# A bidirectional recurrence's inverse levels with joint products of 128 columns, D and the output's state part in one product, the values' part summed in D's bank

### What is the reference?

```python
def _rwkv7_scan(r, w, k, v, z, b):
    # S_t = S_{t-1}(diag(w_t) + z_t b_t^T) + v_t k_t^T, y_t = S_t r_t; (T, G, H, dh) float32, G = 2 directions
    def step(S, inp):
        r_t, w_t, k_t, v_t, z_t, b_t = inp
        s_z = jnp.einsum('ghvk,ghk->ghv', S, z_t)
        S = S * w_t[:, :, None, :] + s_z[..., None] * b_t[:, :, None, :] + v_t[..., None] * k_t[:, :, None, :]
        return S, jnp.einsum('ghvk,ghk->ghv', S, r_t)
    _, y = lax.scan(step, jnp.zeros((G, H, dh, dh), jnp.float32), (r, w, k, v, z, b))
    return y
```

### Which lines change?

- The inverse, its transpose and H lie side by side for each head (`XX`: X^T, H, X^T, X), and for levels 2 to 4 one product of the pair H and X^T with itself, 64 rows by 128 columns, makes both X and X^T. Half of its result is not used. ScalarE moves partitions 0 to 63 of the results (`rows(0)`), VectorE the others (`rows(1)`).
- Level products of all levels above the first go from one half of the partitions to the other; before, they used all four combinations.
- z and r lie side by side for each chunk, so D and Y's state part are one product with 128 columns of weights, in one bank.
- The values' part of D, made and moved ahead of level 1 before (W), is summed in D's bank in the scan. W and its step of the solve are gone.
- U goes to one bank and is made on two quarters. D is moved by VectorE and ScalarE, half each.

```diff
+    def kinds(self, s, d, a, f, h):
+
+        both = self.zr[d][self.rows(a), f, self.index(s, d, h)].rearrange("p (k t) -> p k t", k=2)
+        return both if h else both[:, ::-1]
+
+    def first_kind(self, s, d, a, f, h):
+        return self.zr[d][self.rows(a), f, self.index(s, d, h), (1 - h) * CHUNK:(2 - h) * CHUNK]
 
     def level_products(self, pe, s, lv, d):
-        XT, N, nc = self.XT[s % 2], self.N, self.nc
+        XX, N, nc = self.XX[s % 2], self.N, self.nc
         if lv == 1:
+            pe.wait_ge(self.xcut.sem, self.xcut.at(s + 1))
             if d == 0:
-                pe.wait_ge(self.xcut.sem, self.xcut.at(s + 1))
                 pe.wait_ge(self.bkmoved.sem, self.bkmoved.at(2 * s + 1))
-            else:
-                pe.wait_ge(self.wmoved.sem, self.wmoved.at(2 * s + 2))
         else:
             pe.wait_ge(self.xm.sem, self.xm.at(self.level(s, lv - 1, d)))
+            pe.wait_ge(self.xv.sem, self.xv.at(self.vlevel(s, lv - 1, d)))
         pe.wait_ge(self.picked.sem, self.picked.at(5 * s + lv))
-        order = self.BANKED[lv]
-        for i in range(len(order[0])):
+        for hd in range(4):
             for h in range(2):
-                for g in range(2 if order[1] else 1):
-                    hd = order[g][i]
-                    to = self.rows(h ^ g)
-                    last = nc.tensor.matmul(self.pr.bank[2 * d + g][to, i * CHUNK:(i + 1) * CHUNK], N[self.rows(h), lv % 2, 4 * d + hd],
-                                            XT[self.rows(h), d, 1, self.slot_of(lv, 1, hd)], start=True, stop=True)
+                to = self.rows(h if lv == 1 else 1 - h)
+                last = nc.tensor.matmul(self.pr.bank[2 * d][to, hd * CHUNK:(hd + 1) * CHUNK], N[self.rows(h), lv % 2, 4 * d + hd],
+                                        XX[self.rows(h), d, hd, 3], start=True, stop=True)
         last.then_inc(self.hs.sem, 1)
 
     def inverse_products(self, pe, s, lv, d):
-        XT, H, nc = self.XT[s % 2], self.H, self.nc
+        XX, nc, bank = self.XX[s % 2], self.nc, self.pr.bank
         pe.wait_ge(self.hm.sem, self.hm.at(self.level(s, lv, d)))
         if lv == 1:
             pe.wait_ge(self.seeded.sem, self.seeded.at(s + 1))
             if d == 0:
                 pe.wait_ge(self.bkmoved.sem, self.bkmoved.at(2 * s + 2))
-        order = self.BANKED[lv]
-        made = order[0] + order[1]
-        if lv < 5:
-            for i in range(len(order[0])):
-                for h in range(2):
-                    for g in range(2 if order[1] else 1):
-                        hd = order[g][i]
-                        r, at = self.rows(h ^ g), 2 * P + i * CHUNK
-                        nc.tensor.matmul(self.pr.bank[2 * d + g][self.rows(h), at:at + CHUNK], XT[r, d, 0, self.slot_of(lv, 0, hd)], H[r, d, made.index(hd)],
-                                         start=True, stop=True)
-        for i in range(2):
+        for hd in range(4):
             for h in range(2):
-                for g in range(2):
-                    hd = self.TURNED[lv][g][i]
-                    r, to, at = self.rows(h ^ self.SWAPPED[lv][hd]), self.rows(h ^ self.SWAPPED[lv + 1][hd]), P + i * CHUNK
-                    last = nc.tensor.matmul(self.pr.bank[2 * d + g][to, at:at + CHUNK], H[r, d, made.index(hd)], XT[r, d, 0, self.slot_of(lv, 0, hd)],
-                                            start=True, stop=True)
+                here, there, col = self.rows(h), self.rows(1 - h), slice(hd * CHUNK, (hd + 1) * CHUNK)
+                if lv == 1:
+                    H, XT = XX[here, d, hd, 1], XX[here, d, hd, 2]
+                    nc.tensor.matmul(bank[2 * d][here, RW_WIDTH + hd * CHUNK:RW_WIDTH + (hd + 1) * CHUNK], XT, H, start=True, stop=True)
+                    last = nc.tensor.matmul(bank[2 * d + 1][there, col], H, XT, start=True, stop=True)
+                elif lv < 5:
+                    both = XX[there, d, hd, h:h + 2].rearrange("p q t -> p (q t)")
+                    last = nc.tensor.matmul(bank[2 * d + h][:, hd * P:(hd + 1) * P], both, both, start=True, stop=True)
+                else:
+                    last = nc.tensor.matmul(bank[2 * d + 1][there, col], XX[there, d, hd, 1], XX[there, d, hd, 2 * h], start=True, stop=True)
         last.then_inc(self.xs.sem, 1)
 
...
                                                 self.bm[d][rows[a], f, tok], start=True, stop=True)
         last.then_inc(self.xpair.sem, 1)
-        yield
-
-        pe.wait_ge(self.xcut.sem, self.xcut.at(s + 1))
-        for d in range(2):
-            for f in range(2):
-                for h in range(2):
-                    for a in range(2):
-                        hd, at = 2 * f + a, RW_WIDTH + self.half(d, h) * P + f * CHUNK
-                        last = nc.tensor.matmul(B[2 + a][rows[h ^ a], at:at + CHUNK], A[rows[h], 4 * d + hd, 2],
-                                                self.vtok[rows[h], self.tile(s)[d], hd * HD:(hd + 1) * HD], start=True, stop=True)
-        last.then_inc(self.wsum.sem, 1)
         yield
 
...
             for d in range(2):
                 dve.wait_ge(self.hs.sem, self.hs.at(self.level(s, lv, d)))
-                made = B[2 * d][:, 0:RW_WIDTH].rearrange("p (g n) -> p g n", g=2) if lv == 1 else self.banks(2 * d, 0, P)
-                nc.vector.tensor_tensor(self.H[:, d].rearrange("p (g i) t -> p g i t", g=2), halves(made), eye, ALU.add).then_inc(self.hm.sem, 1)
+                nc.vector.tensor_tensor(XX[:, d, :, 1], self.four(B[2 * d][:, 0:RW_WIDTH]), eye, ALU.add).then_inc(self.hm.sem, 1)
             yield
+            if lv < 5:
+                for d in range(2):
+                    dve.wait_ge(self.xs.sem, self.xs.at(self.level(s, lv, d)))
+                    if lv == 1:
+                        dst = XX[:, d, :, 0::2].rearrange("p j q t -> p q j t")
+                        last = nc.vector.tensor_copy(dst, self.four(B[2 * d + 1][:, 0:RW_WIDTH]).unsqueeze(1).to_broadcast([P, 2, 4, CHUNK]))
+                    else:
+                        src = self.pr.psum_pair(self.rows(1), 2 * d * GROUP, (2 * d + 1) * GROUP, 4, P, CHUNK)
+                        last = nc.vector.tensor_copy(XX[self.rows(1), d, :, 0::3].rearrange("p j q t -> p q j t"), src)
+                    last.then_inc(self.xv.sem, 1)
             yield
+
+    def four(self, x):
...
-        if s >= 2:
-            act.wait_ge(self.dmoved.sem, self.dmoved.at(2 * (s - 1)))
-        act.wait_ge(self.wsum.sem, self.wsum.at(s + 1))
-        for a in range(2):
-            nc.scalar.activation(self.W[s % 2][:, :, a], B[2 + a][:, RW_WIDTH:2 * RW_WIDTH].rearrange("p (c n) -> p c n", c=2), ACT.Copy).then_inc(self.wmoved.sem, 1)
-        yield
         for lv in range(1, 6):
             yield
             for d in range(2):
                 act.wait_ge(self.xs.sem, self.xs.at(self.level(s, lv, d)))
-                parts = XT[:, d].rearrange("p q (g i) t -> p g q (i t)", g=2)
-                if lv in (1, 5):
-                    last = nc.scalar.activation(parts[:, :, 0], self.banks(2 * d, P, 2 * P), ACT.Copy)
                 if lv == 1:
-                    last = nc.scalar.activation(XT[:, d, 1].rearrange("p h t -> p (h t)"), B[2 * d][:, RW_WIDTH:2 * RW_WIDTH], ACT.Copy)
-                if 1 < lv < 5:
-                    last = nc.scalar.activation(parts, self.banks(2 * d, P, 3 * P).rearrange("p g (q n) -> p g q n", q=2), ACT.Copy)
+                    last = nc.scalar.activation(XX[:, d, :, 3], self.four(B[2 * d][:, RW_WIDTH:2 * RW_WIDTH]), ACT.Copy)
+                elif lv < 5:
+                    src = self.pr.psum_pair(self.rows(0), (2 * d + 1) * GROUP + CHUNK, 2 * d * GROUP + CHUNK, 4, P, CHUNK)
+                    last = nc.scalar.activation(XX[self.rows(0), d, :, 2:4].rearrange("p j q t -> p q j t"), src, ACT.Copy)
+                else:
...
     def scan_pe(self, pe, s):
-        nc, A, XT, btok = self.nc, self.A[s % 2], self.XT[s % 2], self.btok[s % 2]
-        E, Y = self.pr.bank[4:6], self.pr.bank[6:8]
-        tile, out, rows = self.tile(s), self.out(s), self.rows
-        col = lambda hd: slice(hd * HD, (hd + 1) * HD)
+        nc, A, XX, btok, rows = self.nc, self.A[s % 2], self.XX[s % 2], self.btok[s % 2], self.rows
+        E, U = self.pr.bank[4:6], self.pr.bank[6]
+        tile, out = self.tile(s), self.out(s)
+        col = lambda i: slice(i * HD, (i + 1) * HD)
         pe.wait_ge(self.xm.sem, self.xm.at(10 * (s + 1)))
         for c in range(2):
             n = 2 * s + c
             hf = [self.half(d, c) for d in range(2)]
+            m = n - 2 * self.first_out
+            if out and m:
+                pe.wait_ge(self.ymoved.sem, self.ymoved.at(m))
+            for f in range(2):
+                for g in (1, 0):
+                    for d in range(2):
+                        a = hf[d] ^ g
+                        last = nc.tensor.matmul(E[a][rows(1 - hf[d]), col(2 * d + f)], A[rows(hf[d]), 4 * d + 2 * f + a, 2], self.vtok[rows(hf[d]), tile[d], col(2 * f + a)],
```

(98 more changed lines are left out.)

43 lines of the change are left out of this document (20 added, 23 removed).

### Where does the old version spend its time?

How to read it: one execution, slowest core, us unless ns; L and a number is a source line. 1 busy time by engine, 2 the same in 40 slices (tenths; PEclk the granted TensorE clock), 3 DMA queues, 4 the chain that set the end, 5 groups by cost and what they waited for, 6 DMA issues and landing times. The chain is left out here.

```text
span 2609.4 us, 55071 instructions
## 1 busy us (share of the span) xinstructions
PE 2508.4 (96%) x24405; PEld 1601.8 (61%) x24405; DVE 1081.1 (41%) x2172; ACT 406.7 (16%) x929; POOL 181.1 (7%) x193
## 2 busy tenths in 40 slices
PE   8999999999997799999999998899999999999998
PEld 6658988864556578887487556754343443434534
DVE  3684467225775456785833675431001010010102
ACT  1320100112353320000002434220000000000000
POOL 1000000000003101211100003120000000000000
PEclk9999999999999999999999999999999999999999
DMA  9445466522220123443743240389999999999996
GB/s 332 154 163 176 140 221 226 177 81 97 97 58 4 35 65 129 145 145 108 244 161 127 83 122 4 135 334 369 417 412 414 416 409 417 409 412 416 409 417 274
DMA packets 189501, 584.10 MB, mean 224 GB/s; under 512 B 26000, under 2 KB 41100, under 8 KB 172890
## 3 DMA queue, kind: packets, MB, share of 16 engines
q1 hardware_dynamic: 162899, 511.16, 52.0%
q0 software_dynamic: 16016, 59.04, 6.3%
q10 hardware_dynamic: 10359, 10.47, 1.3%
HBM read 570.89 MB, written 9.76 MB: 223 GB/s over the span
## 5 line engine op out<-in xcount | busy, mean ns | idle before, releaser
L3298 PE MATMUL bank<-work 128*32 128x512 f32 (+1 forms) x4608 | 437.7, 539 | 1.9 <-DMA work<-in_moe_w_up 1.6
L1315 PE MATMUL bank<-normed,weight_ring 128*128 128x256 f32 (+2 forms) x1760 | 362.6, 367 | 5.0 <-PEq L2827 2.2
L1315 PEld LDWEIGHTS bank<-normed,weight_ring 128*128 128x128 f32 x1760 | 308.6, 191 | 56.0 <-issue 16.7
L3298 PEld LDWEIGHTS bank<-work 128*32 128x32 f32 x4608 | 150.3, 110 | 283.8 <-issue 277.2
L1315 PE MATMUL bank<-work,weight_ring 128*128 128x256 f32 (+2 forms) x1104 | 281.9, 415 | 4.4 <-PEq L3021 2.2
L750 PE MATMUL bank<-normed,weight_ring 128*128 128x256 f32 (+1 forms) x832 | 266.2, 480 | 0.0
L1315 PEld LDWEIGHTS bank<-work,weight_ring 128*128 128x128 f32 x1104 | 208.1, 191 | 74.7 <-issue 52.2
L256 DVE SCALAR_TENSOR_TENSOR work<-work,small 128x512 f32<-128x512 f32 x336 | 239.6, 755 | 17.8 <-DMA work<-in_mod_w 11.0
L3517 DVE TENSOR_TENSOR work<-bank,work 128x512 f32<-128x512 f32 (+1 forms) x48 | 27.0, 618 | 511.0 <-PE bank L3298 511.0
L750 PEld LDWEIGHTS bank<-normed,weight_ring 128*128 128x128 f32 x832 | 158.8, 192 | 106.1 <-issue 94.1
L3312 PE MATMUL bank<-work 128*32 128x256 f32 x3072 | 167.6, 379 | 0.1
(11 more groups left out here) (391 smaller groups left out, 2398.2 us busy)
## 6 DMA issues: line engine op xcount, KB each, us to landing
work<-in_moe_w_gate SPq DMA_DIRECT2D x64, 1024.0 KB, 20.0
work<-in_moe_w_down SPq DMA_DIRECT2D x64, 1024.0 KB, 15.0
work<-in_mod_w POOLq DMA_DIRECT2D x48, 1024.0 KB, 5.6
work<-in_moe_w_up SPq DMA_DIRECT2D x64, 768.0 KB, 14.9
weight_ring<-in_w_in SPq DMA_DIRECT2D x40, 1024.0 KB, 5.5
weight_ring<-in_moe_w_up SPq DMA_DIRECT2D x32, 1024.0 KB, 22.9
work<-in_moe_w_up SPq DMA_DIRECT2D x32, 1024.0 KB, 22.4
weight_ring<-in_moe_w_down SPq DMA_DIRECT2D x32, 1024.0 KB, 18.4
```

Of the source, the lines that this page charges most:

```text
L1315: last = nc.tensor.matmul(self.banks(gi)[j][:, to], w[:, k, j * P:(j + 1) * P], a, start=k0 + k == 0, stop=k0 + k == final)
L3298: last = nc.tensor.matmul(self.bank[3 * up + a][g * R:(g + 1) * R, 0:n].rearrange("p (b j) -> p b j", j=R), xg[:, a, k], w[:, g], start=k ...
```

### How fast was the old version?

| | value |
|---|---|
| time, median of 3 runs | 2605.03 us (2602.59 to 2607.51) |
| profiled execution: time, span | 2611.27 us, 2609.4 us |
| TensorE busy | 2508.4 us (96%), 24405 matmul instructions |
| VectorE, ScalarE, GpSimd busy | 1081.1, 406.7, 181.1 us |
| mean granted TensorE clock | 0.991 |
| first recurrence, first pair product (L454) to the last output move (L693) or output product | 782.2 us to about 897 us |
| second recurrence, the same | 1572.7 us to about 1673 us |

### Faster or slower?

Change in run time: +1.1%.

The changed kernel took 2634.8 us (median of 4, 2632.57 to 2635.24) against 2605.61 us: ratio 1.0111, 95% interval [1.0094, 1.0129], slower beyond the noise. The forecast, 2609.5 us and a range to 2621, missed it.

A forecast was written before the change was run, and what follows sets the result against it. It took both the chain and TensorE's issue time in the two recurrences to count: +0.6 us in each of eight stages and about 0.5 us in each last scan, +5 to +6 us, gave 2609.5 us, range 2597 to 2621.

The forecast's parts named there:

- Net +0.6 us in each of eight stages: Each stage of the two recurrences: the front's gain against the longer levels 2 to 5, net 0.6 us longer.
- About 0.5 us in each last scan: The last scan of each recurrence, beyond the eight stages: about 0.5 us longer.
- the joint D and Y product: In the scan: saves about the 0.2 us that the scan's products on two quarters add.
- The joint inverse products: In the levels: 16 products of 64x128 on two quarters need about 0.86 us, where 32 small ones needed 0.46.
- the level products on two quarters: Levels 2 to 5: 16 instructions take 0.46 us of issue against 0.23 on four quarters.
- Less a little for fewer instructions to fetch: Over the whole kernel: a small unsized saving, taken off the added +5 to +6 us.
- -1.2 to -1.5 us: Front of a stage: levels begin about 1.1 us earlier without the value products; level 1 saves about 0.3 us more.
- The second move on VectorE: In the levels: VectorE takes a second move of some 616 ns besides 423 ns for its own addition.

The follow-up runs named there:

- another run with this order: The kernel before with the changed kernel's order of steps and level products of levels 2 to 5 issued two quarters at a time: 2609.06 us, 1.0021.
- two other variants: The kernel before with the changed kernel's order in stages 1 to 3 only (1.0000), or level products two quarters at a time in its own order (0.9996).

### Why was the prediction wrong?

**Main cause.** The kernel lost 29 us (1.11%), because TensorE's work in the recurrences grew by more than its waits shrank: 207.0 us busy for 166.7, waits of 29.2 us for 47.4. The largest part that is shown on the changed kernel itself is the wide products. With both kinds cut into their useful 64x64 blocks, and Y's state part made later, it was at 1.0063 of the kernel before instead of 1.0111, 0.48% or 12.5 us (the inverse products alone 11 us, D and Y's alone 8 us, so they overlap). Two more parts were priced on the kernel before, and the sum holds only if they add: the order of the steps, 0.20% [0.07, 0.33] or 5 us, and X's moves shared by VectorE and ScalarE, 0.19% more or 5 us, at the edge of the noise. In the changed kernel itself neither gained when it was undone: with an empty step in W's place it was at 1.0124, with all of X's moves on ScalarE at 1.0131.

About 6 us are left (1.0063 less the 1.0039 of the kernel before with the new order and the shared moves), and more if the 3.4 us hold that the values' part gained alone. Most of them may be one wait that the trace shows: D and Y now share a bank, so that the values' products of a chunk wait until ScalarE has moved the Y of the chunk before. TensorE stood idle for 3.6 us in this wait, 4 times about 0.9 us, in the last scans. It was 3.6 us too with both wide products split, so it is no part of the 12.5. No run removed it alone. Also untried alone are the slower pace of the level products, D's move shared by two engines, U on two quarters, and level 1's VectorE copy of 686 ns.

**"Net +0.6 us in each of eight stages" failed first.** Stages 1 and 2 came near that (+0.9, 0.0, +0.2, +0.2 us), but not stage 0, which went from 30.7 to 38.2 us and from 22.2 to 25.4. It has no scan but the late preparation, and the forecast had read only the stages behind it. Taking W's step out shifts every later step by one, so that the late steps fall ahead of the next level instead of between a level's H and its inverse products. TensorE then waited 2.82 us for H at level 2, where it had not waited before. The kernel before with this shift and nothing else showed the same wait, 2.85 us, and stages 0 of 38.0 and 25.8 us, the first with a lower clock (0.82 of full for 0.89); in another run with this order stage 0 took 34.6 us at 0.95. The later stages returned 3 us. Undoing the shift in the changed kernel did not help. The reason that is argued: VectorE now has a second move in each level that the late steps can hold up.

**"About 0.5 us in each last scan" was really +5.0 us at each end.** The forecast had the joint D and Y product save about 0.2 us, and this was of the wrong sign: it took 1.04 us against 0.52 for the same work in two products of 64 columns. It counted the columns streamed, 64, and not the columns of weights, 128. And the forecast gave no time to the wait for Y's moves. Both stand in the chain of the last scans, where nothing hides them. The last scan, the changed kernel and then the kernel before:

```profile
903.43 0.43 DVE L674 TENSOR_TENSOR work<-work 128x256 f32<-128x256 f32 x1
903.87 0.77 ACT L696 ACTIVATE work<-bank 64x256 f32<-64x256 f32 x2 [3.08 <-PE bank L649]
904.69 0.68 PE L605 MATMUL bank<-work 64*64 64x64 f32 x16 [0.86 <-ACT work L696]
905.30 1.11 PE L616 MATMUL bank<-work 64*128 64x64 f32 x16
906.46 0.42 DVE L661 COPY work<-bank 64x256 f32<-64x256 f32 x1 [2.61 <-PE bank L616]
```

```profile
892.35 0.42 DVE L675 TENSOR_TENSOR work<-work 128x256 f32<-128x256 f32 x1
894.02 0.42 DVE L662 TENSOR_TENSOR work<-bank,work 128x256 f32<-128x256 f32 x1 [1.24 <-PE bank L610]
```

From the state's readiness to D's move 2.60 us passed after (903.86 to 906.46): 0.83 waiting for Y's moves (L696), 0.61 for the values' products (L605), 1.16 for the joint product (L616) and its end. Before it was 1.25 us (892.77 to 894.02), but at a granted clock of 0.50; at clock 1.00, as in the run of the kernel before with only the order changed, it was 0.58. With the values' part summed in the scan as the only change, and Y in a bank of its own, it was 1.13. In the changed kernel with D and Y's product split it was 2.36, with Y's half also behind U's products 2.12. So of the 2.0 us more the joint product is about 0.5, the values' products 0.55, and the wait for the shared bank the largest part, 0.83. With the joint products split and Y's part late the ends were 34.5 and 35.1 us at clock 1.00, still 1.1 and 1.9 over before.

The Trainium skill, TensorE: Matmul & The Clock Gate, section "LDWEIGHTS (loading the stationary operand)", has the load go by the columns of weights and not by the rows; by that rule 128 columns take twice as long to load as 64. The trace agrees: streaming 64 columns each, on two row halves, 16 instructions with 64 columns of weights took 0.56 us (851.45 to 852.01) and 16 with 128 columns 1.04 us.

**The joint inverse products were priced nearly right** at 0.86 us for 16 instructions; they took 0.99 (1.98 for 32). The forecast's own rate gives this: 1.98/64 x 4 = 0.12 us for a quarter, 16 instructions over two of four quarters, 0.99 us. What was missed is that TensorE has few gaps left to hide them in: from 851 to 862 us it was busy for 10.88 of 11 us. Splitting them gained 11 us of the kernel.

**What the level products on two quarters cost is open.** The forecast took 0.46 us for one direction's 16 instructions instead of 0.23, and the pace came out so: about 0.5 us in the changed kernel. The run that issued them two quarters at a time on the kernel before stayed at 0.9996, but it took 0.48 us with the end for 16 instructions where the kernel before took 0.46, so it did not have that pace. Issued twice on four quarters they cost 22.5 us, but 15 us of idle time put down to issue came with that.

**"Less a little for fewer instructions to fetch"** stands beside a larger change: the idle time of weight loads for which the profile shows no reason went from 20.7 to 7.4 us. This is idle time and not time of the kernel, which got longer. That a lack of fetched instructions is behind it is argued, not shown; it rose with the count when the level products were issued twice (27.0 to 42.1 us), and with the split inverse products (19.0 us for 7.4).

**"-1.2 to -1.5 us" at the front of a stage** came out near -0.6: level 2 began 8.8 us after the stage's start (847.05 to 855.81) instead of 9.3 (838.51 to 847.84). The values' products did not vanish; they moved ahead of level 1 with the scan. Done alone on the kernel before, the removal gained 3.4 us in all, 0.9987 [0.9976, 0.9998], and nothing on top of two other variants (1.0001 against 1.0000, 0.9995 against 0.9996).

**The second move on VectorE** was counted in its length (616 ns, measured 695), but no time was set for it. Added to the kernel before with the new order it cost 0.19%, 5 us, at the edge of the noise.

### What carries over to other kernels?

Before taking a step out of programs that are interleaved by turns, look at every partner that they are interleaved with, and run the old kernel with only the shifted turns: here four deleted lines priced it. A joint product that widened the weights from 64 to 128 columns took twice as long though it streamed as few, and cutting joint products back to the blocks that are read gained 0.48%. Two results that share a bank also share their waits: the next chunk's D could not start before the last one's Y was moved. Halving a move by partitions did not shorten it. And look in the trace of an experiment whether the edit did to the instructions what it was meant to do, and at which clock they ran, before reading its time.

### What did the runs show of the hardware?

- 64x64 products on four quarters were issued at 14 ns an instruction (in the kernel before the 16 of L620 from 828.57 to 828.80 us), but in bursts with pauses of up to 1.3 us put down to issue. They add up to 20.7 us in both recurrences, and to 7.4 us in the changed kernel with fewer and longer instructions. What the pauses are is not shown.
- 64x64 products from one half of the partitions to the other, on two quarters, took about 0.5 us for 16 in the changed kernel. In the kernel before with the level products issued so that the pair of quarters changed after each eight, 16 took 0.48 us with the end, about 0.26 without it.
- A move of 64 partitions by 512 took ScalarE 590 ns, one of 128 partitions 593 ns.
- The granted clock fell in the waits of the last scan. The windows of the changed kernel and of the one with split inverse products (us, TensorE busy, granted clock, DMA):

```profile
900.00:904.00 4.00, 2.68 (x88) 1.00 0.02 4
904.00:908.00 4.00, 2.74 (x48) 0.87 0.02 4
908.00:912.00 4.00, 2.29 (x35) 0.50 0.00 0
```

```profile
900.00:904.00 4.00, 2.75 (x65) 0.59 0.02 4
904.00:908.00 4.00, 3.24 (x36) 0.50 0.02 4
908.00:912.00 4.00, 2.87 (x48) 0.50 0.00 0
```

At 0.50 TensorE runs at 1.2 GHz. In the first window at 1.00 of the changed kernel TensorE was busy for 2.68 of 4 us; before the fall in the split one it was 2.47 of 4 (896 to 900 us, clock 1.00). The clock fell in the kernel before's last scan too (0.63 from 892 to 896 us). With the inverse products split it fell earlier, and the last stages with their scans took 40.3 and 41.1 us instead of 38.4 and 38.2. The same steps from the state's readiness to D's move took 2.61 us at clock 1.00 and 4.68 at 0.50. So part of what the split saved was given back in this execution; it was the slowest of that kernel's four (2629.19 us, median 2625.19).
